# Sixteen gate units of a decoder step moved from the input projection into the recurrent stage

## The chip, the cores and the metric

One Trainium2 chip, all eight cores, one launch. The metric is the device time of the slowest core in microseconds (us). TensorE multiplies matrices, VectorE (DVE) and ScalarE (ACT) empty its banks and do elementwise work, GpSimd (POOL) helps, SyncE (SP) issues the transfers. The profile is that of the slowest core, core 7.

## The reference, cut to what matters

A one-layer decoder step for a prompt of 1024 tokens and eight samples of 4 tokens, everything in float32. Only what the change touches:

```python
u = rmsnorm(h)                                  # after the first FFN half-step
c_q, c_kv, k_pe, rw, gates = split(u @ w_in)    # gates: 2 x 1024 columns
A = mla(c_q, c_kv, k_pe) @ w_oa
# RWKV-7, 8 heads of 64, per token:
sa = S @ a_t
S  = S * w_t + sa b_t^T + v_t k_t^T
y  = S @ r_t
B = (groupnorm(y) + bonus) * g @ w_ob
g_a, g_b = split(gates)
mix = sigmoid(g_a) * A + sigmoid(g_b) * B
h = h + rmsnorm(mix @ w_out)                    # then the second FFN half-step
```

## The kernel before, in words

Each core computes the whole front for the prompt and its own sample, and the tail for the 132 token columns that are its own (W = 132: 128 of the prompt, 4 of the sample). The stages follow one another: the first FFN, the input projection, the attention stages, the recurrent stage, the tail with the second FFN.

**The input projection** makes 36 units of 128 output columns. Twelve are made for all tokens. The other 24, the near units (`NearUnits`, `InputTail`, L449 to L570), are made for the last 134 columns alone: eight float32 matmuls 128x134 a unit, weights of 512 KB a unit through a ring of six. VectorE empties a unit's bank (L567) and multiplies it by the norm's factor; SyncE stores it. The last 16 of these are the gate units. They go to `gates_dram`, and the tail loads them back (L2861), waits for them on ScalarE (`gates_in`, L2951) and takes their sigmoid (L2952) before VectorE can merge A and B (L3002).

**The recurrent stage** (`rwkv_phase`, from L2104) works in the chunked form of the delta rule: a sample tile of 4 tokens (t = 0) and eight prompt tiles of 128 tokens (t = 1 to 8), each of two blocks of 64 tokens. `RwkvSchedule` (L1987) writes one list of jobs by merging the lists of four tiles: the solve of tile t (`prodb`, `small`, `prodk`, `turn`, then `off` and `grow` five times), the chain of tile t-1 (`rowv`, `row`, `u`, `state` for each block), the preparation of tile t+1, and what follows the chain of an own tile. Every engine walks this list in its order, and does the jobs that are its own; semaphores hold the order between engines. On TensorE the jobs stand at these lines: `prodb` and `prodk` L2651, `small` L2659, `turn` L2640, `off` L2669 and `grow` L2677 (levels 1 to 4; level 5 of both at L2692), `rowv` L2700, `row` L2710, `u` L2726, `state` L2750 and L2754, `norm` L2632. `off` waits for VectorE's transposition `rw_xx` (L2512), `grow` for VectorE's `rw_step`, `u` for `rw_rows`, `prodb` for `rw_bt`.

**Where the data lie.** A head has 64 channels, and a pair of heads fills the 128 partitions, so channels lie by head. Tokens lie by block: block b of a tile stands in partition half b for both heads (`block_rows`). So `prodb` and `prodk` go from either head's half to either block's half and use all four 64x64 quarters of the array; `rowv` and `u` of one block stay inside one quarter. `turn` is four transpositions 128x128. `row` and `u` use two banks a block, emptied half by ScalarE and half by VectorE. Of the eight banks four belong to the chain and four rotate.

A float32 matmul is two instructions in the trace, so that "x16" there is eight matmuls; a transposition is one.

Of the kernel before, what the change touches and what calls it, by code (L numbers as in the profile page):

```python
# [14 lines left out]
P = 128  # L15
# [28 lines left out]
N_IN = 36  # L44
# [4 lines left out]
NEAR_UNITS = KEPT_NEAR + [U_RW + u for u in (0, 1, 2, 3, 13)] + [U_GATE + u for u in range(N_GATE)]  # L49
# [400 lines left out]
class NearUnits:  # L450
# [5 lines left out]
    def __init__(self, nc, ctx, name, src, units, u_hi, u_lo):  # L456
        self.src, self.units, self.u_hi, self.u_lo = src, units, u_hi, u_lo
# [25 lines left out]

    def ready(self, pe, n):
        r, turn = self.place(n)
        pe.wait_ge(self.joined, 1)
        pe.wait_ge(self.loaded[r], 16 * (turn + 1))
# [6 lines left out]
class InputTail:  # L494
# [4 lines left out]
    def __init__(self, w_units, proj, gates, out_stored):  # L499
        self.w_units, self.proj, self.gates, self.out_stored = w_units, proj, gates, out_stored  # L500
# [21 lines left out]
    def sp(self, sp):  # L522
        for i in range(5, N_IN + 5):
# [3 lines left out]
            if not self.kept[n]:  # L527
                unit, cols = IN_ORDER[n], self.columns(n)
                if unit < U_GATE:
                    dst = self.proj[unit, :, cols]  # L530
                else:
                    dst, cols = self.gates[:, unit - U_GATE, :], slice(OWN_AT, LIVE)

# [54 lines left out]
def ffn_phase(nc, env, name, constants, x, g_col, wgu, wd, buf, x_src, then):  # L588
# [4 lines left out]
    with Phase(nc) as ctx:  # L593
# [31 lines left out]
        near = NearUnits(nc, ctx, name + "y", tail.src, nexts, u_hi, u_lo)  # L625
# [1252 lines left out]
class RwkvInputs:  # L1878
# [7 lines left out]
    def __init__(self, nc, ctx, kept, masks):  # L1886
# [8 lines left out]
        self.lora = sb("lora", [P, 3, RWKV_DIM])  # L1895
# [37 lines left out]
    def sp_loads(self, sp):  # L1933
# [8 lines left out]
        sp.dma_start(self.lora[64:P, 1, :], self.lora_w[1]).then_inc(self.consts_in, 16)  # L1942
        sp.dma_start(self.lora[:, 2, :], self.lora_w[2]).then_inc(self.consts_in, 16)
# [43 lines left out]
class RwkvSchedule:  # L1987


    TILES, BANKS, CHAIN_BANKS = 1 + SEQ // P, 8, 4  # L1990
    DIAGONAL_LEVELS = 4

    def __init__(self):
        self.jobs = []
        for i in range(-1, self.TILES + 2):
# [5 lines left out]
            self.jobs += self.merged(main, prep + after) if main else prep + after  # L2001
        self.place_banks()

# [65 lines left out]
    TWO = ("wa", "prodb", "prodk", "small", "rprod")  # L2069
    BY_ACT = ("wa", "g", "turn", "grow", "prodb", "var")  # L2070
    BY_DVE = ("norm", "small", "prodk", "rprod", "off", "y", "state", "mean")
    BY_BOTH = ("row", "u")

    def place_banks(self):
        at, self.bank, self.before, last = 0, {}, {}, {}
        free = self.BANKS - self.CHAIN_BANKS
        self.pe_jobs = [j for j in self.jobs if j[0] in self.BY_ACT + self.BY_DVE + self.BY_BOTH + ("rowv", "ys", "rksum")]
        self.index = {job: n for n, job in enumerate(self.pe_jobs)}
        self.act_count, self.dve_count, act, dve = {}, {}, 0, 0
        for job in self.pe_jobs:  # L2080
            kind, t, b = job
            if kind in ("rowv", "row"):
                first, n = 0, 2
            elif kind in ("u", "state"):
                first, n = 2, 2 if kind == "u" else 1
            elif kind in ("ys", "y"):
                first, n = 3, 1
            else:
                n = 2 if kind in self.TWO else 1
                at = (at + n - 1) // n * n  # L2090
                first, at = self.CHAIN_BANKS + at % free, at + n
# [4 lines left out]
            if kind in self.BY_ACT + self.BY_BOTH:  # L2096
                act += 1
                self.act_count[job] = act
            if kind in self.BY_DVE + self.BY_BOTH:
# [4 lines left out]
def rwkv_phase(nc, env, masks, early, proj, state_in, stream, ob, wkv_prompt, wkv_sample):  # L2104
# [11 lines left out]
    with Phase(nc) as ctx:  # L2116
# [3 lines left out]
        def sem(n):  # L2120
# [3 lines left out]
        dif = sb("dif", [P, 2, H2 * P])  # L2124
# [4 lines left out]
        r, e_r, rt, rk, g_out, bonus, g_w = (sb(n, [P, FULL]) for n in ("r", "e_r", "rt", "rk", "g_out", "bonus", "g_w"))  # L2129
        y, y_sq, y_inv = (sb(n, [P, FULL]) for n in ("y", "y_sq", "y_inv"))  # L2130

        tok_k, tok_b, tok_v = (sb(n, [P, 2, FULL]) for n in ("tok_k", "tok_b", "tok_v"))
# [4 lines left out]
        xf, rows, u_tok = sb("xf", [P, 2, H2, CHUNK]), sb("rows", [P, H2, CHUNK]), sb("u_tok", [P, H2, CHUNK])  # L2137
# [21 lines left out]
            ("y_squared", "y_logged", "y_rooted", "y_scaled", "y_gated", "gated"))  # L2159
        s_stored = env.states_out  # L2160
# [16 lines left out]
        def flips_to(t, n):  # L2177

            return 1 + (t - 1) * (1 + plan.DIAGONAL_LEVELS) + n + 1 if t else 1

# [24 lines left out]
        def block_rows(t, b):  # L2205
            return slice(b * CHUNK, b * CHUNK + block(t))
# [5 lines left out]

        def head_cols(c, e):
            return slice(c * P + e * 64, c * P + e * 64 + 64)
# [12 lines left out]
        def pair_banks(job, m):  # L2227

            first = bank_of[job]
            return ps[:, first:first + 2, 0:m]  # L2230

# [10 lines left out]
        def quadrants(t):  # L2242
            return [(slice(32 * q, 32 * q + 32), 32 * (q % 2)) for q in range(4)] if t else [(slice(0, DEC_SEQ), 0)]

        def rows_of(t):
            return P if t else DEC_SEQ

        @program.sync
        def _(sp):
            sp.dma_start(s0[:, :].rearrange("p (c v) -> p c v", c=NPAIR), state_in.rearrange("c p v -> p c v"))\  # L2250
                .then_inc(s0_in, 16)
            for n in range(RING_UNITS):
                stream.load(sp, n)
            for t in range(1 + early.SLOTS, TILES):
                sp.wait_ge(v_mixed, t - early.SLOTS + 1)
                early.load_tile(sp, t)
            for out, x, n in ((wkv_sample, s1[:, :], states_to(0, 0)), (wkv_prompt, s[:, 0, :], states_to(LAST, 1))):
# [6 lines left out]
        def _(pool):  # L2264
# [5 lines left out]
            for job in jobs:  # L2270
                kind, t, a = job
                if kind == "diff":
# [5 lines left out]
                    wait(pool, v_mixed, t - 1)  # L2278
                    cur, prev = raw_kv(t)
                    pool.tensor_tensor(dif[:, t % 2, 0:H2 * n].rearrange("p (c t) -> p c t", c=H2), prev, cur,  # L2280
# [6 lines left out]
                elif kind == "seed":  # L2287
                    n = rows_of(t)
                    w = min(n, 32)
                    wait_out(pool, ("small", t, 0))  # L2290
                    x = xt[0:n, t % 2, :, 0:w]
                    pool.tensor_tensor(x, x, small_ident[0:n, 0:w].rearrange("p (a t) -> p a t", a=1)
                                       .broadcast_to([n, H2, w]), ALU.add).then_inc(seeded, 1)
                elif kind == "post":
# [3 lines left out]
                    wait_out(pool, ("g", t, 0))  # L2298
                    if t:
# [6 lines left out]
        def _(act):  # L2306
# [3 lines left out]
            for job in jobs:  # L2310
# [6 lines left out]
                elif kind == "expo":  # L2317
                    act.wait_ge(scanned, t + 1)
                    act.preload_act_table_set("natural_log_exp_and_others")
                    if own(t):  # L2320
                        wait(act, rt_done, own_no(t) - 1)
# [22 lines left out]
                elif kind == "half":  # L2344
                    wait_out(act, ("grow", t, plan.DIAGONAL_LEVELS))
                    if t > 2:
                        wait_done(act, ("u", t - 2, 1))
                    act.activation(xf[:, t % 2, :, 0:32], xt[:, t % 2, :, :], ACT.Copy, scale=even[:, 0:1])\
                        .then_inc(halved, 1)
                if job not in plan.act_count:  # L2350
# [21 lines left out]
                elif kind == "turn":  # L2372
                    n, out = rows_of(t), (tok_v, tok_k, tok_b)[a]
                    if t > 1:
                        wait_done(act, ("state", t - 2, blocks(t - 2) - 1))
                    ins = act.activation(out[0:n, t % 2, :], bank[0:n, :], ACT.Copy)
                elif kind == "prodb":
                    n, w = rows_of(t), block(t)
                    ins = act.activation(prod_b[0:n, t % 2, :, 0:w].rearrange("p (e c) t -> p e c t", e=2),
                                         pair_banks(job, NPAIR * w)[0:n].rearrange("p e (c t) -> p e c t", t=w),  # L2380
                                         ACT.Copy)
                elif kind == "grow" and a < 5:
                    n, w = rows_of(t), min(rows_of(t), 32)
                    x = odd_cols(xt[0:n, t % 2, :, :], t, 2 ** a)
# [891 lines left out]
```

## Time and profile before

| | us |
|---|---|
| median of 3 runs (lowest, highest) | 1752.05 (1745.89, 1764.85) |
| the profiled execution | 1750.91 |
| its span, core 7 | 1749.1 |
| spans of the eight cores | 1726.0 to 1749.1 |
| 24 near units | about 943 to 997 |
| recurrent stage on TensorE | about 1184 to 1530 |
| tail | 1535.6 to 1749 |

Span time runs from the first to the last instruction of the profiled core; 1.8 us of the execution lie around it. Positions below are us from the span's start.

### The profile page before, as it was taken

The page shows a single profiled execution, that of the slowest core. Times are in us where ns is not written, and L with a number is a line of the kernel's source. Part 1 is how long each engine was busy: PE and PEld are TensorE (multiplying, and loading weights), DVE is VectorE, ACT ScalarE, POOL GpSimd, SP SyncE. Part 2 cuts the span into 40 slices and gives each one's busy share as a digit, 9 for nine tenths or more (in the row PEclk, how much of TensorE's full clock was granted, in tenths as well). Part 3 has the DMA queues.
Part 4 walks back from the last instruction along what each step waited for, and adds up shares of the span by engine and source line. Part 5 has one row for each costly group of instructions (what it writes and reads, how often), then busy time and mean ns, then how long its engine had stood idle before and what let it go on. Part 6 is the DMA issues. An engine that isn't in the chain of part 4 may idle for free. (4 is left out here: it accounts for less than half of the span.)

```text
span 1749.1 us, 36249 instructions; the slowest of 8 cores (1726.0 to 1749.1 us)
## 1 busy us (share of the span) xinstructions
PE 1586.5 (91%) x16360; PEld 1469.8 (84%) x16360; DVE 671.0 (38%) x1198; ACT 389.4 (22%) x690; POOL 98.9 (6%) x108
## 2 busy tenths in 40 slices
PE   6999999999999999998999796976788889878996
PEld 5999999999999999976999653754677777778996
DVE  3343534524525435368221133345454445221003
ACT  5211111111111111145100032434423232121002
POOL 0000000000000000015000003112001011000000
PEclk9999999999999999999999988895666566599997
DMA  5211211111111112223225715424000000065880
GB/s 150 73 37 37 73 37 37 56 54 37 49 61 37 49 29 70 61 65 94 73 97 155 214 39 173 116 53 153 22 21 18 3 3 4 5 233 195 293 283 13
DMA packets 62586, 143.01 MB, mean 82 GB/s; under 512 B 15000, under 2 KB 31552, under 8 KB 62016
## 3 DMA queue, kind: packets, MB, share of 16 engines
q1 hardware_dynamic: 60128, 131.25, 24.1%
q0 software_dynamic: 2304, 9.44, 1.7%
q8 instruction: 130, 2.13, 0.5%
q14 instruction: 24, 0.20, 0.0%
HBM read 132.93 MB, written 7.72 MB: 80 GB/s over the span
## 5 line engine op out<-in xcount | busy, mean ns | idle before, releaser
L98 PE MATMUL f_psg<-f_u_hi,f_w_hi 128*128 128x344 f32 x672 | 218.6, 325 | 20.2 <-DVE f_u_lo L272 12.0
L98 PE MATMUL f_psu<-f_u_hi,f_w_hi 128*128 128x344 f32 x672 | 215.4, 321 | 0.0
L99 PE MATMUL f_psg<-f_u_lo,f_w_hi 128*128 128x344 f32 x672 | 215.2, 320 | 0.0
L100 PE MATMUL f_psg<-f_u_hi,f_w_lo 128*128 128x344 f32 x672 | 215.1, 320 | 0.0
L99 PE MATMUL f_psu<-f_u_lo,f_w_hi 128*128 128x344 f32 x672 | 215.0, 320 | 0.0
L100 PE MATMUL f_psu<-f_u_hi,f_w_lo 128*128 128x344 f32 x672 | 214.9, 320 | 0.0
L98 PE MATMUL f_psd<-f_hid_hi,f_w_hi 128*128 128x344 f32 x528 | 171.1, 324 | 2.2 <-DVE f_w_lo L736 1.5
L99 PE MATMUL f_psd<-f_hid_lo,f_w_hi 128*128 128x344 f32 x528 | 169.2, 320 | 0.0
L100 PE MATMUL f_psd<-f_hid_hi,f_w_lo 128*128 128x344 f32 x528 | 169.2, 320 | 0.0
L720 ACT ACTIVATE f_w_hi<-f_raw 128x1024 fp32r<-128x1024 f32 x65 | 67.6, 1055 | 394.1 <-PE f_psg L100 144.6
L98 PEld LDWEIGHTS f_psg<-f_u_hi,f_w_hi 128*128 128x128 f32 x672 | 126.6, 188 | 30.2 <-issue 15.2
L905 DVE TENSOR_TENSOR c_x<-c_x,f_psd 128x344 f32<-128x344 f32 x240 | 122.8, 512 | 63.8 <-PE f_psd L100 63.2
L724 DVE TENSOR_TENSOR f_w_lo<-f_raw,f_w_hi 128x1024 fp32r<-128x1024 f32 x55 | 66.5, 1224 | 178.8 <-ACT f_w_hi L720 178.8
L98 PEld LDWEIGHTS f_psu<-f_u_hi,f_w_hi 128*128 128x128 f32 x672 | 126.6, 188 | 0.5 <-issue 0.5
L99 PEld LDWEIGHTS f_psg<-f_u_lo,f_w_hi 128*128 128x128 f32 x672 | 126.7, 188 | 0.2
L100 PEld LDWEIGHTS f_psg<-f_u_hi,f_w_lo 128*128 128x128 f32 x672 | 126.7, 189 | 0.0
L100 PEld LDWEIGHTS f_psu<-f_u_hi,f_w_lo 128*128 128x128 f32 x672 | 126.6, 188 | 0.0
L99 PEld LDWEIGHTS f_psu<-f_u_lo,f_w_hi 128*128 128x128 f32 x672 | 126.5, 188 | 0.0
L98 PEld LDWEIGHTS f_psd<-f_hid_hi,f_w_hi 128*128 128x128 f32 x528 | 99.3, 188 | 6.6 <-DVE c_x L905 2.2
L99 PEld LDWEIGHTS f_psd<-f_hid_lo,f_w_hi 128*128 128x128 f32 x528 | 99.5, 189 | 0.2
L100 PEld LDWEIGHTS f_psd<-f_hid_hi,f_w_lo 128*128 128x128 f32 x528 | 99.3, 188 | 0.0
L2917 PE MATMUL tl_psw<-tl_u,ws_raw 128*128 128x132 f32 x704 | 84.4, 279 | 2.8 <-DVE tl_u L3025 2.8
(415 smaller groups left out, 2222.4 us busy)
## 6 DMA issues: line engine op xcount, KB each, us to landing
ws_raw<-in_tail_units SPq DMA_DIRECT2D x92, 512.0 KB, 4.6
f_raw<-in_ffn_gu SPq DMA_DIRECT2D x44, 512.0 KB, 4.2
f1y_raw<-in_w_in_units SPq DMA_DIRECT2D x24, 512.0 KB, 5.8
f_raw<-in_ffn_d SPq DMA_DIRECT2D x22, 512.0 KB, 3.6
f_raw<-in_w_in_units SPq DMA_DIRECT2D x12, 512.0 KB, 3.9
proj<-c_x SPq DMA_DIRECT2D x9, 516.0 KB, 3.4
c_x<-in_x SPq DMA_DIRECT2D x8, 516.0 KB, 10.5
c_old<-in_x SPq DMA_DIRECT2D x12, 344.0 KB, 3.3
```

Source lines behind the costliest of these rows:

```text
L98: pe.matmul(out, w_hi, x_hi, start=start, stop=False)
L99: pe.matmul(out, w_hi, x_lo, start=False, stop=False)
L100: return pe.matmul(out, w_lo, x_hi, start=False, stop=stop)
L720: act.activation(w_hi[:, slot, :], raw[:, slot, :], ACT.Copy).then_inc(hi_done, 1)
L724: dve.tensor_tensor(w_lo[:, u % 3, :], raw[:, u % 3, :], w_hi[:, u % 3, :], ALU.subtract).then_inc(lo_done, 1)
L905: dve.tensor_tensor(a, a, ps_d[:, n % 2, 0:TB], ALU.add).then_inc(added, 1)
L2917: mm = pe.matmul(ps_w[:, 2 * (n % 2) + a, 0:W], stream.block(unit, c), u[:, c, :], start=c == 0, stop=c == KC - 1)
```

## The change

The 16 gate units leave the near units (`N_IN` 36 becomes 20). POOL writes a copy of the normed activations, `near_u` (128 x 8 x 132), that stays in the core's memory. `WeightStream`, a ring of twelve slots of 512 KB that held the first tail weights, now begins with the 16 gate units; SyncE loads its further units between the recurrent stage's tile loads, each behind a wait for a free slot. `add_gates` puts 16 x 8 jobs `own_gate` into the list, each one matmul 128x132 of the full array into a bank of its own (`GATE_BANK`): one ahead of each `off`, `grow`, `row`, `u` and `state` of the prompt tiles, which are 128 places, 16 in a tile. After a unit's eighth matmul ScalarE copies the bank to `c_gates` (job `own_out`), and TensorE begins the next unit only when that copy is done (`gate_out`). The tail reads `c_gates`, with no load and no `gates_in`.

For the bank, the chain's layout changes: tokens now lie by head, head e of a pair in partition half e (`head_rows`), with the block as an index along the row. `rowv`, `row`, `u`, `state`, `prodb`, `prodk` and `turn` use the two quarters (0,0) and (1,1); `turn` becomes sixteen matmuls 64x64 against the identity. `prodb`, `prodk` and `small` need one bank. `row` is emptied by ScalarE alone, `u` by VectorE alone, each 128 partitions at once. The half of `state` that needs no `u` is a job of its own, `sv`, ahead of `u`. To make room, `dif` has one buffer, `lora` two slots, and `g_w`, `y_sq`, `y_inv` share memory with `r`, `rk`, `e_r`, with waits added on POOL, VectorE and ScalarE.

```diff
-NEAR_UNITS = KEPT_NEAR + [U_RW + u for u in (0, 1, 2, 3, 13)] + [U_GATE + u for u in range(N_GATE)]
+NEAR_UNITS = KEPT_NEAR + [U_RW + u for u in (0, 1, 2, 3, 13)]
...
+        pool.tensor_tensor(self.scaled[:, :, :], self.u[:, :, OWN_AT - NEAR_AT:], rb, ALU.mult).then_inc(self.joined, 1)
...
+    def add_gates(self):
+        places = [m for m, (kind, t, _) in enumerate(self.jobs)
+                  if t > 0 and kind in ("off", "grow", "row", "u", "state")]
+        gates = []
+        for n in range(N_GATE):
+            gates += [("own_gate", n, c) for c in range(KC)]
+        at = {}
+        for m, job in enumerate(gates):
+            at.setdefault(places[m * len(places) // len(gates)], []).append(job)
...
-            out += [("rowv", t, b), ("row", t, b), ("u", t, b)]
-            out += [("ys", t, b), ("y", t, b)] if self.own(t) else []
+            out += [("rowv", t, b), ("row", t, b), ("sv", t, b), ("u", t, b)]
+            out += [("y", t, b)] if self.own(t) else []
...
-    BY_BOTH = ("row", "u")
+    BY_ACT = ("wa", "g", "turn", "grow", "prodb", "row", "var")
+    BY_DVE = ("norm", "small", "prodk", "rprod", "off", "u", "y", "state", "mean")
...
+        def head_rows(t, e):
+            return slice(e * 64, e * 64 + block(t))
...
             for t in range(1 + early.SLOTS, TILES):
                 sp.wait_ge(v_mixed, t - early.SLOTS + 1)
                 early.load_tile(sp, t)
+                for _ in range(2 if t < 7 else 3):
+                    stream.load(sp, next(loads))
...
+                elif kind == "own_out":
+                    act.wait_ge(stream.used, t + 1)
+                    act.activation(gates[:, t, :], ps[:, plan.GATE_BANK, 0:W], ACT.Copy).then_inc(gate_out, 1)
...
+                if kind == "own_gate":
+                    if a == 0:
+                        stream.ready(pe, t)
+                        wait(pe, gate_out, t)
+                    mm = pe.matmul(bank[:, 0:W], stream.block(t, a), near_u[:, a, :], start=a == 0, stop=a == KC - 1)
...
-                    for c in range(NPAIR):
-                        mm = pe.transpose(bank[0:n, c * P:(c + 1) * P], x[:, c * n:(c + 1) * n], env.ident[:, :])
+                                mm = pe.matmul(bank[head_rows(t, e), h * 64:(h + 1) * 64], x[of, block_cols(t, b, c)],
+                                               env.ident[of, of], start=True, stop=True)
...
-            act.wait_ge(gates_in, 16)
             act.activation(gates[:, :, :, :], gates[:, :, :, :], ACT.Sigmoid).then_inc(gates_sig, 1)
```

How the order moves on TensorE, in a prompt tile from its first `turn` to the first `u` of the chain. Before (`c_ident` stands in the rows of `turn`, `rw_s,rw_at` in `row`, `rw_xx,rw_prod_b` in `off`, `rw_xt,rw_step` in `grow`, `rw_kk` in `norm`, `rw_rows,rw_xf` in `u`):

```order
L2640 MATMUL rw_ps<-c_ident,rw_v 128x128 x4
L2710 MATMUL rw_ps<-rw_s,rw_at 64x64 x8
L2640 MATMUL rw_ps<-c_ident,rw_kt 128x128 x4
L2669 MATMUL rw_ps<-rw_xx,rw_prod_b 32x16 x32
L2677 MATMUL rw_ps<-rw_xt,rw_step 32x16 x32
L2632 MATMUL rw_ps<-rw_kk,c_block_ones 128x512
L2726 MATMUL rw_ps<-rw_rows,rw_xf 64x64 x8
```

The trace shows this run of jobs from 1362 to 1371 us. After, the same place of the program (`c_near_u,ws_raw` is `own_gate`, `rw_tok_v,rw_tok_k` is `sv`):

```order
L2692 MATMUL rw_ps<-c_ident,rw_v 64x64 x16
L2644 MATMUL rw_ps<-c_near_u,ws_raw 128x132
L2764 MATMUL rw_ps<-rw_s,rw_at 64x64 x8
L2692 MATMUL rw_ps<-c_ident,rw_kt 64x64 x16
L2800 MATMUL rw_ps<-rw_tok_v,rw_tok_k 64x64 x8
L2644 MATMUL rw_ps<-c_near_u,ws_raw 128x132
L2724 MATMUL rw_ps<-rw_xx,rw_prod_b 32x16 x32
L2681 MATMUL rw_ps<-rw_kk,c_block_ones 128x512
L2644 MATMUL rw_ps<-c_near_u,ws_raw 128x132
L2732 MATMUL rw_ps<-rw_xt,rw_step 32x16 x32
L2644 MATMUL rw_ps<-c_near_u,ws_raw 128x132
L2779 MATMUL rw_ps<-rw_rows,rw_xf 64x64 x8
```

Four gate matmuls have come between the jobs, `turn` is sixteen matmuls in place of four, and `sv` stands ahead of `off`.

On ScalarE, where a gate unit ends in every second prompt tile (`rw_tok_...` empties a `turn`, `rw_xt` a `grow`, `rw_u_tok` a `u`; the table load and the three rows behind it are the exponentials of the next tile's preparation). Before:

```order
L2396 ACTIVATE rw_u_tok<-rw_ps 64x256
L2376 ACTIVATE rw_tok_b<-rw_ps 128x512
L2319 ACT_TABLE_LOAD
L2326 ACTIVATE rw_e_c<-rw_cum 128x8
L2329 ACTIVATE rw_ex<-rw_ex 128x512
L2331 ACTIVATE rw_cum<-rw_cum 128x512
L2385 ACTIVATE rw_xt<-rw_ps 128x32x4
L2385 ACTIVATE rw_xt<-rw_ps 128x16x8
```

After:

```order
L2419 ACTIVATE rw_tok_k<-rw_ps 128x512
L2429 ACTIVATE rw_xt<-rw_ps 128x64x2
L2419 ACTIVATE rw_tok_b<-rw_ps 128x512
L2358 ACT_TABLE_LOAD
L2365 ACTIVATE rw_e_c<-rw_cum 128x8
L2368 ACTIVATE rw_ex<-rw_ex 128x512
L2370 ACTIVATE rw_cum<-rw_cum 128x512
L2391 ACTIVATE c_gates<-rw_ps 128x132
L2429 ACTIVATE rw_xt<-rw_ps 128x32x4
```

The copy of a gate bank, `c_gates`, stands behind the exponentials, ahead of the second `grow`; `rw_u_tok` has gone to VectorE.

## Rows read from the trace of the kernel before

**Rows 1.** The page: the granted clock of TensorE in 40 slices of the span.
```profile
PEclk9999999999999999999999988895666566599997
```

**Rows 2.** Windows, core 7: length, busy PE, PEld, DVE, ACT, POOL, granted clock, DMA, GB/s.
```profile
1210.00:1527.00 317.00, 268.04 (x7374) 231.31 (x7374) 135.73 (x309) 90.83 (x195) 29.39 (x24) 0.60 0.04 10
1283.50:1318.40 34.90, 27.12 (x891) 23.96 (x888) 18.12 (x43) 9.89 (x21) 1.99 (x2) 0.70 0.07 18
1356.75:1396.90 40.15, 33.87 (x879) 29.36 (x879) 17.07 (x38) 10.06 (x21) 1.99 (x2) 0.50 0.01 3
```

**Rows 3.** Timeline of VectorE: the last plain near unit and the last gate unit.
```profile
963.09 0.30 DVE L567 TENSOR_TENSOR c_x<-f_psg,n_rb 128x134 f32<-128x134 f32 x1 [2.08 <-DMA proj<-c_x]
...
996.60 0.30 DVE L567 TENSOR_TENSOR c_x<-f_psu,n_rb 128x134 f32<-128x134 f32 x1 [0.55 <-PE f_psu L490]
```

**Rows 4.** Waits of TensorE from 1210 to 1527 us: total, times, longest.
```profile
PE rw_ps L2669 <- DVE rw_xx L2512: 15.4, 15, 3.0
PE rw_ps L2651 <- DVE rw_bt L2496: 10.9, 6, 2.5
...
PE rw_ps L2692 <- DVE rw_step L2560: 4.7, 7, 1.0
PE rw_ps L2677 <- DVE rw_step L2556: 4.4, 8, 0.9
PE rw_ps L2726 <- DVE rw_rows L2563: 1.7, 2, 0.8
```

**Rows 5.** Timeline of TensorE in the tile from 1356.75 us: start, duration, form.
```profile
1356.75 1.13 PE L2651 MATMUL rw_ps<-rw_at,rw_bt 64*64 64x64 f32 x32 [1.68 <-DVE rw_bt L2496]
1357.81 0.89 PE L2659 MATMUL rw_ps<-rw_at,rw_bt 64*32 64x32 f32 x64
...
1363.23 1.12 PE L2710 MATMUL rw_ps<-rw_s,rw_at 64*64 64x64 f32 x16
1364.28 1.11 PE L2640 MATMUL rw_ps<-c_ident,rw_kt 128*128 128x128 f32 x4
1365.32 1.05 PE L2669 MATMUL rw_ps<-rw_xx,rw_prod_b 32*32 32x16 f32 x64
...
1369.86 1.97 PE L2726 MATMUL rw_ps<-rw_rows,rw_xf 64*64 64x64 f32 x16
1371.76 1.11 PE L2640 MATMUL rw_ps<-c_ident,rw_bt 128*128 128x128 f32 x4
1373.85 1.12 PE L2750 MATMUL rw_ps<-rw_tok_v,rw_tok_k 64*64 64x64 f32 x16
1374.73 1.09 PE L2754 MATMUL rw_ps<-rw_u_tok,rw_tok_b 64*64 64x64 f32 x16
```

**Rows 6.** Timeline of ScalarE in the same tile.
```profile
1373.52 1.28 ACT L2319 ACT_TABLE_LOAD   x1
...
1375.46 0.61 ACT L2331 ACTIVATE rw_cum<-rw_cum 128x512 f32<-128x512 f32 x1
```

**Rows 7.** Timeline of all engines where the tail begins.
```profile
1535.56 0.34 SPq L2861 DMA_DIRECT2D tl_gates<-gates  x1
1535.57 1.28 ACT L2952 ACT_TABLE_LOAD   x1 [3.39 <-PEq L81]
...
1535.61 2.10 PE L2879 MATMUL tl_psw<-c_oa,ws_raw 128*128 128x132 f32 x8 [4.81 <-PEq L81]
...
1537.50 1.68 PE L2879 MATMUL tl_psw<-c_ob,ws_raw 128*128 128x132 f32 x8
...
1539.02 1.06 PE L2879 MATMUL tl_psw<-c_oa,ws_raw 128*128 128x132 f32 x8
...
1539.92 1.06 PE L2879 MATMUL tl_psw<-c_ob,ws_raw 128*128 128x132 f32 x8
1541.11 1.96 ACT L2952 ACTIVATE tl_gates<-tl_gates 128x2112 f32<-128x2112 f32 x1 [4.25 <-DMA tl_gates<-gates]
...
1543.74 1.14 PE L2879 MATMUL tl_psw<-c_oa,ws_raw 128*128 128x132 f32 x8 [2.76 <-DVE tl_part L3002]
```

More of the change, by code:

```diff
@@ L527, in sp @@
             if not self.kept[n]:
[L528 to L532, printed above, removed]
+                cols = self.columns(n)
+                dst = self.proj[IN_ORDER[n], :, cols]
                 sp.wait_ge(self.unit_out, 5 + n)
@@ L2001, in __init__ @@
             self.jobs += self.merged(main, prep + after) if main else prep + after
+        self.add_gates()
         self.place_banks()
+    def add_gates(self):
[7 more added lines that the diff above has]
+            at.setdefault(places[m * len(places) // len(gates)], []).append(job)
+        out, ended = [], None
+        for m, job in enumerate(self.jobs):
+            if m in at:
+                if ended is not None:
+                    out.append(("own_out", ended, 0))
+                    ended = None
+                for kind, n, c in at[m]:
+                    if c == 0 and ("own_out", n - 1, 0) not in out and n > 0:
+                        out.append(("own_out", n - 1, 0))
+                        ended = None
+                    out.append((kind, n, c))
+                    ended = n if c == KC - 1 else ended
+            out.append(job)
+        if ended is not None:
+            out.append(("own_out", ended, 0))
+        self.jobs = out
     @staticmethod
@@ L2067, in merged @@
         return out
-    TWO = ("wa", "prodb", "prodk", "small", "rprod")
-    BY_ACT = ("wa", "g", "turn", "grow", "prodb", "var")
-    BY_DVE = ("norm", "small", "prodk", "rprod", "off", "y", "state", "mean")
-    BY_BOTH = ("row", "u")
+    BY_ACT = ("wa", "g", "turn", "grow", "prodb", "row", "var")
+    BY_DVE = ("norm", "small", "prodk", "rprod", "off", "u", "y", "state", "mean")
+    BY_NONE = ("rowv", "sv", "rksum", "own_gate")
     def place_banks(self):
         at, self.bank, self.before, last = 0, {}, {}, {}
-        free = self.BANKS - self.CHAIN_BANKS
-        self.pe_jobs = [j for j in self.jobs if j[0] in self.BY_ACT + self.BY_DVE + self.BY_BOTH + ("rowv", "ys", "rksum")]
-        self.index = {job: n for n, job in enumerate(self.pe_jobs)}
+        fixed = {"rowv": self.ROW_BANK, "row": self.ROW_BANK, "u": self.U_BANK, "sv": self.STATE_BANK,
+                 "state": self.STATE_BANK, "own_gate": self.GATE_BANK}
+        free = self.BANKS - self.FIXED_BANKS
+        self.pe_jobs = [j for j in self.jobs if j[0] in self.BY_ACT + self.BY_DVE + self.BY_NONE]
+        self.index = {job: n for n, job in enumerate([j for j in self.pe_jobs if j[0] != "own_gate"])}
         self.act_count, self.dve_count, act, dve = {}, {}, 0, 0
@@ L2081, in place_banks @@
             kind, t, b = job
[L2082 to L2087, printed above, removed]
+            if kind in fixed:
+                first, n = fixed[kind], 1
             else:
-                n = 2 if kind in self.TWO else 1
+                n = 2 if kind == "wa" else 1
                 at = (at + n - 1) // n * n
-                first, at = self.CHAIN_BANKS + at % free, at + n
+                first, at = self.FIXED_BANKS + at % free, at + n
             self.bank[job] = first
@@ L2253, in _ @@
                 stream.load(sp, n)
+            loads = iter(range(RING_UNITS, RING_UNITS + N_GATE))
             for t in range(1 + early.SLOTS, TILES):
```

319 lines of the change are left out of this document (170 added, 149 removed).

## The prediction

> **What bounds the kernel now.** I read the page first, for the granted clock along the span [rows 1]. It is near full through the FFN and the projection, falls to five and six tenths in slices 28 to 35, which are the recurrent stage, and is full again in the tail. Then I read the windows [rows 2]: from 1210 to 1527 us TensorE is busy 268 of 317 us, VectorE 136, ScalarE 91. TensorE sets the pace there, at a mean grant of 0.60, which between the levels 0.50 and 1.00 is a fifth of the time at 2.4 GHz. Two tiles of the same work show what the clock is worth: 34.90 us at 0.70 and 40.15 us at 0.50, so 2.6 us a tile for each 0.1.
>
> Next came the waits in that stretch [rows 4]. Those at places where a gate matmul will stand, ahead of `off`, `grow` and `u`, are 15.4 + 4.7 + 4.4 + 1.7 = 26.2 us in 32 waits. The largest other, 10.9 us ahead of `prodb`, has no gate at it and stays: VectorE makes `bt` after it has emptied `state`.
>
> Last I looked where the gate units cost their time now. VectorE empties the last plain near unit at 963.09 and the last gate unit at 996.60 [rows 3], 33.5 us later. In the tail TensorE waits 2.76 us for the first merge, behind the load of the gates at 1535.56 and the sigmoid that starts at 1541.11 [rows 7].
>
> **The change part by part**, against the profiled execution of 1750.9 us, which is 1.1 us below the median of the runs.
>
> *Removed.* The 16 units in the projection: −33.5. Nothing lies beside them that the next stage needs, so all of it goes. In the tail the table load (1.28) and the sigmoid (1.96) now start at once and end about 1538.8, before the first eight matmuls' results are due (1539.0) [rows 7]: −2.8.
>
> *The gate matmuls.* Four matmuls 128x132 took 1.89 us from 1535.61 to 1537.50, at the low clock, 0.47 each; four took 0.90 from 1539.02 to 1539.92, at the full clock, 0.225 each [rows 7]. At a fifth of the time full: 128 x (0.8 x 0.47 + 0.2 x 0.225) = +53.9.
>
> *Changes of shape.* Each gate matmul uses the whole array between jobs on 32x32 or 64x64 parts. Eight matmuls 64x64 took 0.88 from 1373.85 to 1374.73, followed by the same shape, and 1.05 from 1363.23 to 1364.28, followed by another [rows 5]: 0.17 a change, some 0.15 with the clock's share. Counted along TensorE's order in the recurrent stage there are 173 changes before and 326 after, so 153 more: 23.4. Of those some 32 fall where TensorE waits anyway: +18.5. The ends are 0 (all hidden) and twice that.
>
> The Trainium skill says the same in "TensorEngine Tiling (Array Packing)", section Tiling Modes: a change of tiling mode drains the engine. The 0.17 us agrees. It speaks against spreading gates one by one; a rule that makes every change cost more than the row is rival C.
>
> *The waits.* A gate matmul fills 0.42 of a wait, if it has no wait of its own. Between `grow` and the next `off` stand two (the order's second piece), so the 15 waits of 1.03 lose 0.84 each, 12.6; those at level 5 (7) and at `grow` (8) have one gate each, 2.9 and 3.4; the two of `u` go: −20.6. The ends are −26.2 (all of it) and −13.4 (32 times one gate).
>
> *The halves.* From starts at the low clock [rows 5]: `prodb` and `prodk` take sixteen matmuls in 1.06 on four quarters (1356.75 to 1357.81); on two they take twice 0.88, so 16 jobs x +0.70 = +11.2. `turn` goes from 1.04 (1364.28 to 1365.32) to 1.76: 24 jobs x +0.72 = +17.3. `rowv` and `u`, 1.90 in one quarter (1369.86 to 1371.76), go to 0.88: 32 jobs x −1.02 = −32.6. The sum is −4.1, and −3.7 at the stage's clock. If the faster jobs gain only what a group's own duration shows (1.97 to 1.12) and the slower ones take twice 1.12, it is 18.9 + 28.8 − 27.2 = +20, which is the upper end. I take −3.7, as starts count no overlap.
>
> *New waits.* TensorE's next unit waits for ScalarE's copy of the bank, and its whole queue stands behind it. In every second tile the copy lies behind the exponentials, from 1373.52 to 1376.07, 2.6 us [rows 6]. Between the third `turn` and the next unit TensorE has two gates, an `off` and half a `state`, some 2.9 us at the low clock. ScalarE has the emptying of the `turn` (0.6, the size of the last row of [rows 6]), the 2.6, and the copy (estimated at 0.3 for 132 columns against 512): 3.5. That is 0.6 us in four tiles, +2. The ends are 0 and, with the 2.6 us bare in eight tiles, +21. SyncE's tile loads are now queued behind ring loads that wait for gate units; a tile is loaded at least a tile's length (34.90 us) ahead of its use, which covers it. The added waits of the shared buffers lie on VectorE, ScalarE and POOL, which have 181, 226 and more us idle in the 317: 0, and if the cover fails, some 0.6 us each, an elementwise instruction as in [rows 6]. The chain has one evacuation for each `row` and `u` as before, at the same 256 columns: 0.
>
> *The clock.* Tiles of the same work were granted 0.50 and 0.70 [rows 2]. The gate matmuls are of the kind that follows one another in the tail, where the grant rose from 0.5 to full between 1537.50 and 1539.02 [rows 7]: eight instructions took 1.68 and then 1.06. But here each lies alone among jobs like those of the tile at 0.50, and `turn` leaves the full array. I take the value nearer to that tile's neighbours than to the tail, +0.04 on 0.60: 9 tile lengths x 2.6 x 0.4 = −9.5. The ends are 0 and +0.20, which is −47.
>
> The Trainium skill ("TensorE: Matmul & The Clock Gate", Part 1) says that activity releases the throttle, between just these two levels. By it more work in the waits could lift the clock far more than I take; that is rival B, and no row here shows gates between small jobs.
>
> *The sum:* −33.5 − 2.8 + 53.9 + 18.5 − 20.6 − 3.7 + 2 − 9.5 = +4.3, so 1755.
>
> **The rivals.**
>
> A, the forecast: moved work comes back nearly whole, since 26 us of waits cannot hold 54 us of matmuls at the low clock. 1755, own range 1738 to 1775.
>
> B, the clock: with the waits filled, the stage is granted 0.80 in place of 0.60. For it: the tile at 0.70 did the same jobs as that at 0.50 [rows 2], so this work has been granted more before. Against it: in the tile at 0.50 TensorE worked in 33.9 of 40.2 us, and the grant stayed low. It gives −47 in place of −9.5: 1717.
>
> C, the drain: in the recurrent stage each change of shape costs twice the row, 0.34 us, because a lone full-array matmul has to fill and empty the whole depth with nothing before or behind it to hide that, and this idle time also keeps the clock from rising. For it: a hundred and more lone pieces, none in the trace of before. Against it: the one price that shows is 0.17, with a transposition over the full array on one side. It gives +18.5 and +9.5 more: 1783. It decides from about 0.30 us a change on, where the sum passes 1%.
>
> D, the change does not do what it says, and gates wait for weights or ScalarE instead of filling waits: ScalarE's 2.6 us bare in eight tiles gives +21 in place of +2: 1774. Against it: twelve of the sixteen units are in the ring before the stage, as the tail's were.
>
> **How the numbers follow.** A 0.42, B 0.27, C 0.26, D 0.05. The forecast is A's. The range takes most of B and C: 1710 to 1792. A measurement of this kernel can tell about 1%, 17 us. Faster by more than that: most of B and a little of A, 0.27. Slower: most of C, some of A, part of D, 0.31. Within: 0.42.
>
> **What would show it.** In the changed profile the near units end about 33 us earlier, and the tail has no wait before its second pair of units. The windows of the recurrent stage should be about 41 us longer (1210 to 1527 becomes some 355 us), at a grant of 0.62 to 0.66; four tenths of the 26 us of waits may remain, the 10.9 at `prodb` in full. The start-to-start of a gate matmul and the job behind it should be 0.47 + 0.17 at 0.50. `rowv` and `u` should take about 1.0, `turn` 1.8. A grant above 0.72 makes it B; gaps above 0.3 us around gates with no wait make it C; waits of `own_gate` for ScalarE or a DMA above 10 us make it D. I am wrong if `turn`, `prodb` and the rest of the halves cost more than the +20 of their upper end, or if less than 13 us of the waits go.

## The result and the profile after

The changed kernel took 1731.7 us in the median, against 1751.0 before; the ratio is 0.9871, 95% interval 0.9836 to 0.9906. The medians are over four runs each; the ratio leaves out one run of the changed kernel, at 1810.1 us, in which one die was granted a lower clock. The forecast was 1755, so it missed by 23 us and in the sign. In one later comparison on another chip the ratio was 0.9916 (0.9898 to 0.9934).

The profiled execution of the changed kernel has its slowest core on the other die. The times of a stage below are therefore means over the eight cores of one execution, worked out from the trace: from the first to the last matmul of the stage. Two executions of one kernel differ by up to 2.7 us in the stage here. "Grant" is the mean granted clock in the stage, "idle" its length less TensorE's busy time.

| | near units | recurrent stage | grant | busy | idle | tail | span |
|---|---|---|---|---|---|---|---|
| before | 53.6 | 344.1 | 0.59 | 284.5 | 59.7 | 213.3 | 1737.8 |
| after | 14.9 | 365.8 | 0.71 | 320.9 | 44.9 | 210.6 | 1718.4 |
| difference | −38.7 | +21.6 | +0.12 | +36.4 | −14.8 | −2.6 | −19.4 |

The three differences of length make −19.7, which is the span's −19.4 but for 0.3. The move took away 38.7 and 2.6 us and cost 21.6; the prediction had −33.5, −2.8 and +40.6. So the miss is 5 us in what was removed and 19 us in the stage.

The page's clock line of after (slices of 43 us; compare [rows 1]), and the window of the whole recurrent stage on core 7:

```profile
PEclk9999999999999999999999889956667678789998
```

```profile
1126.50:1492.60 366.10, 321.57 (x8510) 270.32 (x8510) 147.86 (x350) 105.85 (x238) 37.71 (x33) 0.71 0.15 46
```

Where [rows 1] have 5s and 6s, the changed kernel has 6s, 7s and 8s. Core 7 was granted 0.71 over the stage, where [rows 2] show 0.60 for most of it before.

VectorE at the near units, core 7 after; [rows 3] answer to it. The first row is the first near unit, the second the last:

```profile
945.84 0.30 DVE L569 TENSOR_TENSOR c_x<-f_psg,n_rb 128x134 f32<-128x134 f32 x1 [0.60 <-PE f_psg L496]
...
959.06 0.30 DVE L569 TENSOR_TENSOR c_x<-f_psu,n_rb 128x134 f32<-128x134 f32 x1 [1.93 <-DMA proj<-c_x]
```

And before, two plain near units in the middle of their row:

```profile
951.85 0.30 DVE L567 TENSOR_TENSOR c_x<-f_psg,n_rb 128x134 f32<-128x134 f32 x1 [1.54 <-PE f_psg L490]
956.12 0.30 DVE L567 TENSOR_TENSOR c_x<-f_psu,n_rb 128x134 f32<-128x134 f32 x1 [3.97 <-DMA proj<-c_x]
```

Before, the sixth emptying of a unit came 4.3 us after the fifth, where the first ones follow each other in 1.83: SyncE's loads of gate weights and stores of units alternate there, and VectorE waits for the store of a unit. With eight units only the last emptying waits for one. So a part of the gate units' cost stood ahead of their own rows: from the first to the eighth emptying it is 16.2 us before and 13.2 after.

Another part is a row that I misread. The unit of 963.09 in [rows 3] is stored to `gates`, so it is the first gate unit; the last plain unit is the one ahead of it:

```profile
960.72 0.30 DVE L567 TENSOR_TENSOR c_x<-f_psu,n_rb 128x134 f32<-128x134 f32 x1 [1.83 <-DMA proj<-c_x]
961.04 0.33 SPq L535 DMA_DIRECT2D proj<-c_x  x1
...
963.42 0.33 SPq L535 DMA_DIRECT2D gates<-c_x  x1
```

From 960.72 to 996.60 it is 35.9 us and not 33.5. The 2.4 of the row and the 3.0 of the plain units make the 5 us by which the near units gave more than forecast.

Waits of TensorE in the prompt tiles, 1158 to 1490 us, core 7 after (total, times, longest), as [rows 4]:

```profile
PE rw_ps L2704 <- DVE rw_bt L2540: 8.4, 5, 1.7
PE rw_ps L2732 <- issue: 8.2, 6, 2.8
PE rw_ps L2644 <- ACT c_gates L2391: 4.8, 4, 1.4
PE rw_ps L2724 <- issue: 3.3, 3, 1.6
PE rw_ps L2724 <- DVE rw_xx L2556: 1.3, 2, 0.8
...
PE rw_ps L2747 <- DVE rw_step L2607: 0.2, 1, 0.2
```

The 15.4 us ahead of `off` are 1.3, the 4.7 at level 5 are 0.2, the wait for `bt` is 1.7 us a tile (1.8 before), and the new wait for ScalarE's copy is 4.8 (four times, as forecast, but longer than 0.6 each). The rows with `issue` are idle time for which the profile shows nothing that TensorE waited for: 11.5 us at `grow` and `off`, where it was 8.2 before.

A lone gate matmul with its weight load (PEld), at the low and then at the full clock, core 7 after; each row's start against the next one's is what it cost:

```profile
1306.91 0.50 PEld L2644 LDWEIGHTS rw_ps<-c_near_u,ws_raw 128*128 128x128 f32 x2
1306.91 0.81 PE L2644 MATMUL rw_ps<-c_near_u,ws_raw 128*128 128x132 f32 x2
1307.65 1.12 PE L2747 MATMUL rw_ps<-rw_xx,rw_prod_b 32*64 32x32 f32 x32
...
1310.44 0.49 PE L2644 MATMUL rw_ps<-c_near_u,ws_raw 128*128 128x132 f32 x2
1310.86 0.83 PEld L2808 LDWEIGHTS rw_ps<-rw_u_tok,rw_tok_b 64*64 64x64 f32 x16
```

It is 0.74 us at the low clock (1306.91 to 1307.65) and 0.42 at the full (1310.44 to 1310.86). The forecast had 0.47 + 0.17 = 0.64 and, worked out the same way, about 0.31.

Jobs of the new layout, same core: a `turn` at the full clock, a `u` (its next row is the gate at 1306.91) and a `prodb` at the low:

```profile
1288.38 1.15 PE L2692 MATMUL rw_ps<-c_ident,rw_bt 64*64 64x64 f32 x32
1289.46 0.49 PE L2644 MATMUL rw_ps<-c_near_u,ws_raw 128*128 128x132 f32 x2
...
1305.86 1.12 PE L2779 MATMUL rw_ps<-rw_rows,rw_xf 64*64 64x64 f32 x16
...
1313.55 1.98 PE L2704 MATMUL rw_ps<-rw_at,rw_bt 64*64 64x64 f32 x32 [1.67 <-DVE rw_bt L2540]
1315.45 0.76 PE L2714 MATMUL rw_ps<-rw_at,rw_bt 64*32 64x32 f32 x40
```

From start to start they took 1.08, 1.05 and 1.90 us. The forecast had 1.76 for `turn` and `prodb` and 0.88 for `u`, all at the low clock.

In the tail the sigmoid ends at 1500.35, before the matmuls that the first merge needs have ended, and TensorE no longer waits for the merge, as [rows 7] let expect:

```profile
1498.38 1.97 ACT L3005 ACTIVATE c_gates<-c_gates 128x2112 f32<-128x2112 f32 x1
...
1500.78 1.75 PE L2933 MATMUL tl_psw<-c_oa,ws_raw 128*128 128x132 f32 x8
...
1501.09 0.50 DVE L3055 TENSOR_TENSOR tl_part<-tl_psw,c_gates 128x132 f32<-128x132 f32 x2 [3.72 <-PE tl_psw L2933]
```

### The profile page after: what moved, and what is told of

Same layout as the page of the kernel before. It is cut to its first block and busy times, and to the rows that moved or that the text cites. A ratio compares the mean times of both kernels' runs of the same rounds, so it can differ in the third digit from the quotient of the medians.

```text
span 1725.5 us, 37555 instructions; the slowest of 8 cores (1707.4 to 1725.5 us)
## 1 busy us (share of the span) xinstructions
PE 1593.0 (92%) x17068; PEld 1468.8 (85%) x17068; DVE 665.4 (39%) x1172; ACT 389.0 (23%) x695; POOL 103.5 (6%) x110
## 5 line engine op out<-in xcount | busy, mean ns | idle before, releaser
L722 ACT ACTIVATE f_w_hi<-f_raw 128x1024 fp32r<-128x1024 f32 x65 | 67.6, 1054 | 395.7 <-PE f_psg L100 146.1
```

Of the source, the lines that this page charges most:

```text
L722: act.activation(w_hi[:, slot, :], raw[:, slot, :], ACT.Copy).then_inc(hi_done, 1)
```

## The experiments

Theory 1: gate matmuls lift the clock of the stage. Theory 2: the new layout does, and it saves more than was forecast. Theory 3: the filling of the waits does. Theories 4 and 5, formed after the first runs, ask which part of the layout it is: the turns as matmuls (4), or `rowv` and `u` on two quarters at once (5). All numbers of the table are means over eight cores as above; ratios are to the kernel before in the same comparison.

| run | stage | grant | busy | idle | ratio (95%) |
|---|---|---|---|---|---|
| before | 344.1 | 0.59 | 284.5 | 59.7 | |
| before, no gates | 343.6 | 0.59 | 284.7 | 58.9 | 0.9799 (0.9752 to 0.9846) |
| the same, turns as matmuls | 344.6 | 0.65 | 284.4 | 60.2 | 0.9778 (0.9739 to 0.9817) |
| after, no gates | 334.2 | 0.69 | 258.6 | 75.6 | 0.9717 (0.9669 to 0.9765) |
| the same, `rowv` and `u` by head | 340.1 | 0.68 | 271.0 | 69.2 | none |
| the same, `sv` late | 340.6 | 0.68 | 262.9 | 77.7 | 0.9702 (0.9539 to 0.9865) |
| after | 365.8 | 0.71 | 320.9 | 44.9 | 0.9871 (0.9836 to 0.9906) |
| after, gates of 8 columns | 361.1 | 0.67 | 316.0 | 45.1 | 0.9865 (0.9835 to 0.9895) |
| gates elsewhere | 369.4 | 0.72 | 311.7 | 57.8 | 0.9926 (0.9892 to 0.9959) |
| gates in fours | 356.0 | 0.72 | 296.5 | 59.6 | 0.9838 (0.9808 to 0.9868) |
| gates in eights | 353.1 | 0.75 | 286.1 | 67.0 | 0.9855 (0.9805 to 0.9905) |
| eights at `prodb`, `grow` 3 | 358.7 | 0.75 | 291.0 | 67.6 | 0.9854 (0.9821 to 0.9887) |
| eights at `norm`, `off` 4 | 338.4 | 0.77 | 276.7 | 61.8 | 0.9752 (0.9732 to 0.9772) |

**Before, without gates.**

```diff
-N_IN = 36
+N_IN = 20
-NEAR_UNITS = ... + [U_GATE + u for u in range(N_GATE)]
+NEAR_UNITS = ...
-            sp.dma_start(gates[:, :, :, :], gates_dram...).then_inc(gates_in, 16)
+            dve.memset(gates[:, :, :, :], 0.0).then_inc(gates_in, 1)
```

> The kernel before, with the gate units left out altogether: the near units are 8 in place of 24, and the tail takes the sigmoid of zeros that VectorE writes, with no load. This gives the price of what the change removes. By the prediction's terms it is 33.5 + 2.8 us less than before, about 1715. By the reading of the changed profile, where the near units take 14.8 us in place of 54, it is 39 + 2.8 less, about 1709. The recurrent stage should be as before in both: about 345 us at a grant of 0.59.

The near units took 14.9 us and the tail 210.5, the stage was as before: the span fell by 42.3 (1737.8 to 1695.5, means over the cores). The removal is worth 38.7 + 2.8, and the prediction's 33.5 was too little.

**After, without gates.**

```diff
-        self.add_gates()
+            pool.memset(gates[:, :, :], 0.0)
```

The loads of the gate weights go too.

> The changed kernel with the gate jobs left out of the recurrent stage, and zeros written in their place by POOL: the new layout of the tokens alone. Theory 1, that the gate matmuls lift the clock: without them the grant falls back to about 0.60, TensorE waits some 26 us again at off, grow and u, and the stage takes 340 to 348 us, as in the kernel before without gates. Theory 2, that the layout saves more than the 3.7 us of the prediction and brings the clock with it: the grant stays at 0.66 or more, and the stage takes 325 us or less.

Window of the stage, core 7:

```profile
1126.70:1458.90 332.20, 256.80 (x8254) 224.70 (x8254) 150.21 (x350) 101.61 (x223) 36.30 (x33) 0.69 0.08 24
```

Neither as theory 1 nor as theory 2 had it. The grant is 0.69 with no gate matmul in the stage, so theory 1 falls for gates one by one: of the rise from 0.59 to 0.71 the layout brings 0.10, and the lone gates, with all else they change, 0.02. The stage is 9.4 us shorter than in the kernel before without gates, not 3.7, but also not 20. TensorE is busy 26 us less and idle 17 us more. The gates then cost 365.8 − 334.2 = 31.5 us: 62.2 more busy, 30.7 less idle.

The 17 us of idle time that the layout adds are not waits that the profile can name. Gaps above 0.15 us without a releaser ("issue": the profile shows nothing that ended them) add up to 29.7 us in the stage, against 8.0 in the kernel before without gates (means over the cores); all other waits fall from 49.9 to 45.0. Such gaps can lie inside a job, as on core 7:

```profile
1316.07 0.56 PE L2727 MATMUL rw_ps<-rw_xt,rw_step 32*32 32x16 f32 x45
1317.99 0.50 PE L2727 MATMUL rw_ps<-rw_xt,rw_step 32*32 32x16 f32 x19 [1.36 <-issue]
```

On the eight cores 121 of them are longer than 1 us, and 115 of these begin 0.45 to 1.8 us after a 16 KB transfer of a DMA queue that carries instructions has started; for random moments of the stage it is 27 in 100. So TensorE seems to wait for its own instructions there. No run tests this.

Where the 9.4 are: between the heads of the first and the last prompt tile the two kernels take the same, 256.4 and 256.3 us (means over the cores), though TensorE is granted 0.69 there in place of 0.61: it is busy 14 us less and idle 14 us more; from the last tile's head to the stage's end 61.1 and 49.8, while the start of the stage takes 2.1 more. Two rows show the gain at the end, the `u` of the two blocks of the last chain, core 7. Before:

```profile
1507.07 1.93 PE L2726 MATMUL rw_ps<-rw_rows,rw_xf 64*64 64x64 f32 x16 [0.83 <-DVE rw_rows L2563]
...
1517.81 1.94 PE L2726 MATMUL rw_ps<-rw_rows,rw_xf 64*64 64x64 f32 x16 [0.84 <-DVE rw_rows L2563]
```

After, without gates:

```profile
1445.76 1.04 PE L2774 MATMUL rw_ps<-rw_rows,rw_xf 64*64 64x64 f32 x16
...
1451.68 0.68 PE L2774 MATMUL rw_ps<-rw_rows,rw_xf 64*64 64x64 f32 x16
```

A block took 10.7 us before and 5.9 here. This last chain (from the last `state` of the chain before to its own last, means over the cores) takes 21.5 us at a grant of 0.50 on every core before, and 11.9 at 0.86 here. By the prediction's −1.02 for each `rowv` and `u` it would gain 4.1 us; it gained 9.6.

**Turns as matmuls, in the old layout.**

```diff
-                        mm = pe.transpose(bank[0:n, c * P:(c + 1) * P], x[:, c * n:(c + 1) * n], env.ident[:, :])
+                        mm = pe.matmul(bank[0:n, c * P:(c + 1) * P], x[:, c * n:(c + 1) * n], env.ident[:, :],
+                                       start=True, stop=True)
```

> The kernel before without gates, with each of the 24 turns as four matmuls 128x128 against the identity in place of four transpositions. Without gates the new layout was granted 0.69 where the old one was granted 0.59. Theory 4, that the turns as matmuls lift the grant: here it is 0.65 or more. Theory 5, that it is rowv and u on two quarters at once: it stays at 0.60 or less, and the stage is longer than the 344 us of the kernel before without gates by some 24 x 0.67 = 16 us.

The window of its stage, core 7:

```profile
1128.00:1470.80 342.80, 283.06 (x7654) 245.51 (x7654) 150.30 (x360) 106.59 (x234) 35.40 (x32) 0.65 0.09 27
```

The grant rose to 0.65 with nothing else changed, as theory 4 had it, and the stage grew by 1.0 us, not by 16. (The edit changes 27 turns, three of them in the sample tile.) What the longer turns cost was given back by the clock: of the 192 turns of the prompt tiles on the eight cores 156 ran wholly at the full clock, where 105 did as transpositions, and TensorE's busy time stayed at 284.4 us. The last chain, which has no turns, stayed at 21.5 us and 0.50.

**`rowv` and `u` by head.**

```diff
-                    for c in range(NPAIR):
-                        for e in range(2):
+                    for e in range(2):
+                        for c in range(NPAIR):
```

> The changed kernel without gates, with the matmuls of rowv and u ordered by head, four of head 0 and then four of head 1 of each pair, so that they no longer run on two quarters at once: this takes back one part of the layout. Theory 5, that these jobs' halving is what the layout gains: the stage is 20 us or more above the 334 us of the changed kernel without gates, the grant falls below 0.65, and the two blocks of the last chain take some 10 us each again. Theory 4: the grant stays at 0.69, and the stage grows by what 34 jobs lose at that clock, 32 x 0.6 to 0.9 us less what lies in waits, 10 to 20 us.

The stage grew by 5.9, the grant stayed at 0.68, and the last chain took 12.9 us at 0.83. So theory 5 is not borne out, as far as this edit goes. It takes back only part of the pairing: a `rowv` in it takes 1.53 us from start to start at the low clock, where one quarter alone took 1.90 and pairs take 1.05.

**`sv` late.**

```diff
-            out += [("rowv", t, b), ("row", t, b), ("sv", t, b), ("u", t, b)]
+            out += [("rowv", t, b), ("row", t, b), ("u", t, b)]
             out += [("y", t, b)] if self.own(t) else []
-            out += [("state", t, b)]
+            out += [("sv", t, b), ("state", t, b)]
```

> The changed kernel without gates, with sv moved back to where the kernel before had its matmuls, just ahead of state. The last chain, which has no gates, no turns and no solve beside it, takes 21.5 us at a grant of 0.50 before and 11.9 us at 0.86 with the new layout. If the place of sv is the cause, it is above 17 us here and the grant below 0.70. If it is the halves (the jobs of a pair on the two diagonal quarters), it stays at 12 to 14 us and above 0.80.

Between the two: the last chain took 14.7 us at 0.71, the stage 6.4 more. The place of `sv` is worth some of the gain, the rest of the layout most of it; which part of the rest, this run does not show.

**Gates of 8 columns.**

```diff
-                    mm = pe.matmul(bank[:, 0:W], stream.block(t, a), near_u[:, a, :], start=a == 0, stop=a == KC - 1)
+                    mm = pe.matmul(bank[:, 0:8], stream.block(t, a), near_u[:, a, 0:8], start=a == 0, stop=a == KC - 1)
```

> The changed kernel with gate matmuls of 8 columns in place of 132, at the same 128 places; the other 124 columns of the gates are left out and hold zeros. What is left of a gate matmul is its change of shape and its weights. If a lone gate costs 0.42 us at the full clock because streaming its columns is 0.225 and the rest, 0.195, is the change of shape, TensorE is busy 25 to 35 us longer than in the changed kernel without gates (259 us), against 62 with all columns, and the stage stays within 10 us of its 334. If the changes of shape are nearly free, it is busy under 10 us longer.

One such gate with its weight load, core 7, low clock:

```profile
1306.14 0.50 PEld L2645 LDWEIGHTS rw_ps<-c_near_u,ws_raw 128*128 128x128 f32 x2
1306.14 0.59 PE L2645 MATMUL rw_ps<-c_near_u,ws_raw 128*128 128x8 f32 x2
1306.66 1.12 PEld L2725 LDWEIGHTS rw_ps<-rw_xx,rw_prod_b 32*32 32x32 f32 x64
```

The expectation missed. TensorE is busy 57 us longer than without gates, nearly as much as with all columns (62), and the stage is 361.1. A lone gate costs 0.52 us at the low clock with 8 columns and 0.74 with 132, while its two weight loads take 0.50. So what a lone gate pays is in the main its own weight load, which stands bare; the other 124 columns add 0.22. By the rows those columns are worth 0.22 us a gate at the low clock and 0.10 at the full (0.42 and 0.32), some 20 us in 128 gates as an estimate, but busy time fell by 5 only, as the grant fell from 0.71 to 0.67.

**Gates elsewhere.**

```diff
-                  if t > 0 and kind in ("off", "grow", "row", "u", "state")]
+                  if t > 0 and kind in ("prodb", "small", "prodk", "turn", "rowv", "sv", "norm")]
```

The copy of the bank follows at once behind a unit here and in the runs below, so the place of the gates is not the only thing that changes: a gate's wait for the copy falls from 4.8 to 0.8 us.

> The changed kernel with the 128 gate matmuls ahead of prodb, small, prodk, turn, rowv, sv and norm, where TensorE seldom waited, in place of off, grow, row, u and state. Theory 1, the gates as such lift the clock: the grant is about 0.70 as in the changed kernel, the waits at off and grow come back in part, and the stage takes 375 to 390 us against 366. Theory 3, it is the filling of the waits that lifts the clock: the grant is 0.62 or less, and the stage takes 395 us or more.

Waits on core 7:

```profile
PE rw_ps L2724 <- DVE rw_step L2594: 14.5, 20, 4.5
...
PE rw_ps L2716 <- DVE rw_xx L2548: 4.2, 4, 1.5
PE rw_ps L2696 <- DVE rw_bt L2532: 3.7, 6, 1.2
```

The waits at `grow` came back and those at `bt` shrank. The grant stayed at 0.72, against theory 3, and the stage was 369.4, only 3.6 us above the changed kernel, so 128 places with waits are worth little against 128 other places: there TensorE is 13 us more idle and 9 us less busy.

**Gates in fours and in eights.**

```diff
-            at.setdefault(places[m * len(places) // len(gates)], []).append(job)
+            at.setdefault(places[m // 8 * 8 * len(places) // len(gates)], []).append(job)
```

In fours, 4 stands in place of 8.

> The changed kernel with four gate matmuls in a row at each of 32 places, four in a tile; the copy of the bank follows at once. If the changes of shape are what the lone matmuls lose, this lies between the changed kernel (366 us of stage) and the run with eight in a row (353): 357 us. If the filling of waits counts more, it is below both: 350 us or less.

> The changed kernel with the eight matmuls of a gate unit one behind the other at 16 places, two in a tile, in place of one at each of 128 places; the copy of the bank follows at once. A lone gate matmul costs 0.74 us at the low and 0.42 at the full clock in the changed profile, against 0.47 and 0.225 in a row, so the changes of shape are worth some 27 us over the stage. Theory 1: the grant stays near 0.70, the price of the gates falls by 27, and 20 of the 24 us of filled waits come back: stage about 360 us, 5 us less than the changed kernel. Theory 3: the grant falls to 0.65 or less, and the stage takes 375 us or more.

> Eight gate matmuls in a row at 16 places once more, for a comparison with the changed kernel on the same chip: if the 13 us of the stage are real, the time is 10 to 14 us below it, 0.6 to 0.8%.

> The changed kernel as it is, beside the two below on one chip: 0.983 to 0.991 of before, stage 366 us.

The stage is 356.0 in fours, 353.1 in eights (355.7 in a second execution), against 365.8 and 365.4. In eights TensorE is busy 34.8 us less than with lone gates and idle 22.1 more: runs hide loads and save changes of shape, and that is more than the waits give. The fours came out as expected if the changes of shape decide (357). In eights theory 1 holds in part: the grant is 0.75, against 0.69 without gates and 0.71 with lone ones, and that is in the 34.8 too. On one chip the eights had 0.9850 (0.9823 to 0.9877), the changed kernel 0.9916 (0.9898 to 0.9934).

**Eights at other places.** The edits come on top of the one for eights.

```diff
-                  if t > 0 and kind in ("off", "grow", "row", "u", "state")]
+                  if t > 0 and (kind == "prodb" or (kind, a) == ("grow", 3))]
```

> The changed kernel with the eight matmuls of a unit in a row, as in the run with 16 places, but the places are the head of each tile, ahead of prodb, and ahead of the third grow. With 16 places elsewhere TensorE still waited 10.3 us for bt ahead of prodb. A unit takes 1.8 to 3.8 us there, more than a wait of 1.7. If these waits are free room, the stage is some 8 us shorter than the 353 us with the places of that run, 345, and the time is 8 us below it. If the grant of the clock depends on where the units stand, it moves from 0.75 and the stage with it.

```diff
+                  if t > 0 and (kind == "norm" or (kind, a) == ("off", 4))]
```

> Eight gate matmuls in a row, ahead of norm, which uses the whole array itself, and ahead of the fourth off. That saves eight changes of shape against the other run with 16 places: 2 us. If only the count of the changes matters, the stage is 351 to 353 us; if the place does, by the clock or by the waits there, it differs by more than 4 us.

Ahead of `prodb` the stage got longer by 5.6 (3.0 against the second execution), not shorter by 8. The waits there did go, from 10.8 to 0.4 us, but the gaps without a releaser grew from 24.0 to 32.1, and TensorE was busy 4.9 more. Ahead of `norm` and `off` 4 it is 338.4, 4.2 us above no gates at all. Two units and what follows them, core 7:

```profile
1289.44 2.07 PE L2636 MATMUL rw_ps<-c_near_u,ws_raw 128*128 128x132 f32 x16
1291.35 1.02 PE L2673 MATMUL rw_ps<-rw_kk,c_block_ones 128*128 128x512 f32 x2
...
1300.99 3.89 PE L2636 MATMUL rw_ps<-c_near_u,ws_raw 128*128 128x132 f32 x16
1304.81 0.72 PE L2716 MATMUL rw_ps<-rw_xx,rw_prod_b 32*32 32x16 f32 x64
```

The unit ahead of `norm` ran at the full clock, 1.91 us for eight (1289.44 to 1291.35), the one ahead of `off` 4 at the low clock, 3.82, and the `off` behind it at the full (0.72 against 1.05 in [rows 5]). This is the fastest version that makes the gates: 1706.8 us, 0.9752 (0.9732 to 0.9772) of before. That the places make 15 us against the other eights is measured; which of the two places does it, and whether by the clock (0.77) or by the shapes, was not taken apart.

## Why the prediction was wrong, step by step

*Removed: −33.5 and −2.8.* Measured −38.7 and −2.6. The tail's step was right. The first was mis-sized: 963.09 is the row of the first gate unit, which leaves out 2.4 us, and the gate units' loads and stores delayed plain units ahead of it by 3.0.

*The clock: +0.04 on 0.60, from the gate matmuls, −9.5.* This is the step that failed. The grant rose by 0.12. By the prediction's own 23.6 us for each 0.1 that is −28, so by this estimate 19 of the 23 us between the forecast and the result lie here. The stage's times agree: the forecast had +59.2 of busy time and −18.6 of idle time, and +36.4 and −14.8 were measured, so the miss is in the busy time. It is not the size of the jobs, which at the low clock took longer than forecast: `prodb` 1.90 in place of 1.76, `rowv` and `u` 1.05 in place of 0.88, a lone gate 0.74 in place of 0.64. They ran at the full clock more often: 183 of the 192 turns on the eight cores did so wholly, against 102 before, and 554 of the 1024 gates.

And the source was wrong: without any gate the grant is 0.69. Turning the transpositions into matmuls, which I priced at +17.3 of work at the low clock and put on the other side of the clock ("`turn` leaves the full array"), raised it by itself from 0.59 to 0.65. Rival B had the grant at 0.80 and 1717; the truth lies between it and the forecast, by another mechanism than B's, since the kernel with gates away from the waits was granted as much.

*The halves: −3.7.* With the clock in it, −9.4. In the tiles the sum comes out at nothing, as the prediction's terms have it once the last chain is taken out. That is luck: the grant rose there by 0.08, and idle time that the prediction did not have took back what the busy time gave. By the 23.6 us for each 0.1 the halves alone would cost some +14, an estimate near the upper end of +20. The gain is in the last chain, whose clock I had not priced.

*Gates and changes of shape: +53.9 and +18.5.* Measured 62.2 more busy. The size was near by luck too. A lone gate costs 0.27 us more than one in a row at the low clock, not 0.17; at a fifth of the time full, 128 x (0.8 x 0.74 + 0.2 x 0.42) would be 86.5, but over half of the gates ran at the full clock. The Trainium skill ("TensorEngine Tiling (Array Packing)", section Tiling Modes) says that a change of mode drains the engine. The runs agree that lone matmuls between other shapes are dear, 0.74 against 0.47 us, but with 0.50 us of loads in each, they show the load and cannot show what the drain alone costs.

*The waits: −20.6.* Measured −30.7 of idle time, with the new waits in it. On the prediction's own path it was near: at `off`, `grow` and `u` the waits with a releaser fell from 23.6 to 6.3 us (means over the cores), and the 26.2 us of [rows 4] to 1.5. The other 17.0 us are the gaps without a releaser that the new layout has (29.7, and 12.7 with the gates), of which the prediction knew nothing.

*New waits: +2.* Measured 4.8, at the four places named.

*The rivals C and D.* C had twice the price for a change of shape and no rise of the clock. The price of 0.27 us lies nearer to C's 0.34 than to my 0.17, but the clock rose. Of D only the 4.8 us for ScalarE appeared.

What stays open: which property of the halves lifts the grant in the last chain from 0.50 to 0.86. The place of `sv` has a part in it, the order of `rowv` and `u` by head little, `turn` none; a version with all of `rowv` and `u` in one quarter but the rest as now was not tried. Open is also what brings the other 0.04 of the layout's 0.10, and whether the gaps without a releaser are waits for instructions.

## What to carry to other kernels

Work that is moved into another stage is best moved in runs, and the places of the runs have to be tried: here 128 lone matmuls cost 31.5 us, the same in eights 18.9 (21.5 in a second execution), and in eights at two other places, one of them next to a job that uses the whole array, 4.2. Waits were worth less as places than they looked, and a lone matmul brings its weight load with it. And a stage at the low clock has to be priced with its clock as a result: a variant that does more work a job may be free there, which only a run of that part alone shows.

## What the runs showed of the hardware

A float32 matmul 128x128 of 8 columns between jobs of other shapes took 0.52 us at the low clock, of 132 columns 0.74; in a row, 132 columns took 0.47. Two weight loads 128x128 took 0.50 us there. Replacing 27 times four transpositions 128x128 by four matmuls against the identity raised the granted clock of a stage of 344 us from 0.59 to 0.65, with no more than 1.0 us in its length. In the new layout without gates, TensorE stood idle 29.7 us in gaps without a releaser, and 115 of the 121 gaps above 1 us began 0.45 to 1.8 us after the start of a 16 KB instruction transfer.
